# Attention up-projection in three fp32r products per slab instead of one fp32 product, and one x tile scaled by two engines

## What was changed

`upA` takes its slabs through the same splitting as the others (32 units become 24; four more splits for GpSimd, four for VectorE, eight for ScalarE), and multiplies the high and the rest of each head's transposed attention output in three fp32r products. ScalarE writes the high part of each head (`yaT_hi`), VectorE the rest (`yaT_lo`); for the last head ScalarE writes the high part straight from PSUM, and only the third product of each half waits for the rest. The eighth x tile is scaled in halves by VectorE and ScalarE, and the second half's transposes wait for the tiles that they read. The whole table `AT` is laid out anew: nearly every entry moves, by up to some hundred tenths of a unit, a few by more; what computes what is otherwise as before. Of `AT`, a few lines are shown.

```diff
--- before.py
+++ after.py
@@ -96,133 +96,134 @@
 AT = {
...
-    "PE x": [540, 560, 630, 640, 650, 680, 710, 720],
-    "PE vec": [830],
+    "PE x": [520, 530, 600, 630, 640, 650, 680, 710],
+    "PE vec": [920],
...
-    "ACT yA_last": [11378],
+    "ACT yA_last": [11313],
...
+    "DVE ya_lo": [10986, 11048, 11243, 11316],
...
 }
@@ -296,8 +297,8 @@
         elif name == "yB":
             add(name, "yB", None, 2, 1)
         elif name in ("upA", "upB"):
-            add(name, "up", 0 if name == "upA" else 1, 32 if name == "upA" else 24, 2,
-                [(name, k, half * HALF) for k in range(HEADS) for half in range(2)], late_split=name == "upB")
+            add(name, "up", 0 if name == "upA" else 1, 24, 2,
+                [(name, k, half * HALF) for k in range(HEADS) for half in range(2)], late_split=True)
         elif name == "ab":
             add("ab", "ab", None, 32, 2)
         elif name == "qB":
@@ -357,6 +358,8 @@
         scope = ExitStack()
         ybT_hi = sb(scope, "ybT_hi", [P, HEADS, P], F32R)
         ybT_lo = sb(scope, "ybT_lo", [P, HEADS, P], F32R)
+        yaT_hi = sb(scope, "yaT_hi", [P, HEADS, P], F32R)
+        yaT_lo = sb(scope, "yaT_lo", [P, HEADS, P], F32R)
         scope.close()
         w_raw = sb(ctx, "w_raw", [P, RAW_RING, HALF])
         w_hi = sb(ctx, "w_hi", [P, SPLIT_RING, HALF], F32R)
@@ -534,7 +537,7 @@
         coef_ready, pc_ready, l_ready = sig("coef_ready", 2), sig("pc_ready"), sig("l_ready", 4)
 
         gated_b, gated, m_ready, mT_mm, mT_ready, sum_ready = sig("gated_b"), sig("gated"), sig("m_ready"), sig("mT_mm"), sig("mT_ready"), sig("sum_ready")
-        out_mm, yA_last_mm, yA_last = sig("out_mm"), sig("yA_last_mm"), sig("yA_last")
+        out_mm, yA_last_mm, ya_hi_ready, ya_lo_ready = sig("out_mm"), sig("yA_last_mm"), sig("ya_hi_ready"), sig("ya_lo_ready")
 
 
         N_CONSTS, N_UNITS = 10, 5
@@ -896,6 +899,9 @@
             round_h(6)
             split_hi(5)
             round_h(7)
+            act.wait_ge(row_r_ready.sem, row_r_ready.at(7))
+            act.wait_ge(row_sq_act.sem, row_sq_act.at(SQ_ACT.index(7)))
+            act.activation(x_in[:, 7, HALF:DM], x_in[:, 7, HALF:DM], ACT.Copy, scale=row_r[:, 7:8]).then_inc(x_scaled_act.sem, 1)
             for n in range(NK, NK + 4):
                 round_h(n)
             for s in range(6, 8):
@@ -1206,6 +1212,8 @@
                 elif what == "yA":
                     bank = bank_filled(JOBS[f"yA{arg}"].banks[0])
                     act.activation(yT[:, 0, arg, :], bank[:, 0:P], ACT.Copy).then_inc(bank_free.sem, 1)
+                    act.wait_ge(bank_free.sem, bank_free.at(JOBS[f"yA{arg}"].banks[0]))
+                    act.activation(yaT_hi[:, arg, :], yT[:, 0, arg, :], ACT.Copy).then_inc(ya_hi_ready.sem, 1)
                 elif what == "yB":
                     bank = bank_filled(JOBS["yB"].banks[0])
                     act.activation(yT[:, 1, :, :], four(bank), ACT.Copy).then_inc(bank_free.sem, 1)
@@ -1233,7 +1241,7 @@
                 elif what == "yA_last":
                     act.wait_ge(bank_done.sem, bank_done.at(JOBS["upA"].banks[0] - 1))
                     act.wait_ge(yA_last_mm.sem, 1)
-                    act.activation(yT[:, 0, HEADS - 1, :], PS[:, 4, 0:P], ACT.Copy).then_inc(yA_last.sem, 1)
+                    act.activation(yaT_hi[:, HEADS - 1, :], PS[:, 4, 0:P], ACT.Copy).then_inc(ya_hi_ready.sem, 1)
 
             levels = [(p, n) for p in range(PAIRS) for n in (1, 2, 3)]
             events = in_order(
@@ -1267,9 +1275,13 @@
 
             def rest_of_x(n):
 
-                pe.wait_ge(x_scaled.sem, x_scaled.at(NT - 1))
+                pe.wait_ge(x_scaled.sem, x_scaled.at(6))
                 pe.wait_ge(h_lo_ready.sem, h_lo_ready.at(n - 4))
                 for t in range(4):
+                    if n == NK and t == 3:
+                        pe.wait_ge(x_scaled.sem, x_scaled.at(7))
+                    if n == NK + 4 and t == 3:
+                        pe.wait_ge(x_scaled_act.sem, x_scaled_act.at(2))
                     mm = transpose_x(n, t)
                 mm.then_inc(xT_ready.sem, 1)
 
@@ -1481,32 +1493,29 @@
 
             def up(job):
 
+                rows_hi, rows_lo = (yaT_hi, yaT_lo) if job.arg == 0 else (ybT_hi, ybT_lo)
                 if job.arg == 1:
                     pe.wait_ge(yb_lo_ready.sem, 1)
                 for k in range(HEADS):
                     if job.arg == 0 and k < HEADS - 1:
-                        pe.wait_ge(bank_free.sem, bank_free.at(JOBS[f"yA{k}"].banks[0]))
+                        pe.wait_ge(ya_lo_ready.sem, ya_lo_ready.at(k))
                     elif job.arg == 0:
                         pe.wait_ge(mx_ready.sem, 2 * HEADS)
                         pe.wait_ge(ya_ready.sem, ya_ready.at(k))
                         pe.transpose(PS[:, 4, 0:P], y_own[:, 0, k * P:(k + 1) * P], ident[:, :]).then_inc(yA_last_mm.sem, 1)
-                        pe.wait_ge(yA_last.sem, 1)
+                        pe.wait_ge(ya_hi_ready.sem, ya_hi_ready.at(k))
                     for half in range(2):
                         if k == 0:
                             bank_for(job.banks[half])
                         bank, s = PS[:, bank_of(job.banks[half]), :], job.slabs[2 * k + half]
-                        if job.arg == 1:
-                            hi, lo = late_slab(s)
-                            for i, (rows, part) in enumerate([(ybT_hi, hi), (ybT_hi, lo), (ybT_lo, hi)]):
-                                mm = pe.matmul(bank, rows[:, k, :], part, start=k == 0 and i == 0, stop=k == HEADS - 1 and i == 2)
-                                if i == 2:
-                                    mm.then_inc((bank_done if k == HEADS - 1 else w_used).sem, 1)
-                                yield
-                        else:
-                            mm = pe.matmul(bank, yT[:, 0, k, :], raw_slab(s), start=k == 0, stop=k == HEADS - 1)
-                            mm.then_inc((bank_done if k == HEADS - 1 else w_used).sem, 1)
-                            for _ in range(4):
-                                yield
+                        hi, lo = late_slab(s)
+                        for i, (rows, part) in enumerate([(rows_hi, hi), (rows_hi, lo), (rows_lo, hi)]):
+                            if job.arg == 0 and k == HEADS - 1 and i == 2:
+                                pe.wait_ge(ya_lo_ready.sem, ya_lo_ready.at(k))
+                            mm = pe.matmul(bank, rows[:, k, :], part, start=k == 0 and i == 0, stop=k == HEADS - 1 and i == 2)
+                            if i == 2:
+                                mm.then_inc((bank_done if k == HEADS - 1 else w_used).sem, 1)
+                            yield
 
             main, done = fill(), [0]
 
@@ -1767,7 +1776,7 @@
 
             def scale_rows(t):
                 dve.wait_ge(row_r_ready.sem, row_r_ready.at(t))
-                if t in (2, 3):
+                if t in (2, 3, 7):
                     dve.tensor_scalar(x_in[:, t, 0:HALF], x_in[:, t, 0:HALF], row_r[:, t:t + 1], None, ALU.mult).then_inc(x_scaled.sem, 1)
                     return
                 dve.tensor_scalar(x_in[:, t, :], x_in[:, t, :], row_r[:, t:t + 1], None, ALU.mult).then_inc(x_scaled.sem, 1)
@@ -2010,6 +2019,12 @@
                 dve.scalar_tensor_tensor(out=y_own[:, 0, cols], in0=o_raw[:, h, :], scalar=o_r[:, 1, h:h + 1], in1=z[:, 0, cols],
                                          op0=ALU.mult, op1=ALU.mult).then_inc(ya_ready.sem, 1)
 
+            def rest_of_ya(h):
+
+                dve.wait_ge(ya_hi_ready.sem, ya_hi_ready.at(h))
+                rows = yT[:, 0, h, :] if h < HEADS - 1 else PS[:, 4, 0:P]
+                dve.tensor_tensor(yaT_lo[:, h, :], rows, yaT_hi[:, h, :].bitcast(F32), ALU.subtract).then_inc(ya_lo_ready.sem, 1)
+
             def gate_b(half):
 
                 dve.wait_ge(bank_free.sem, bank_free.at(max(JOBS["upB"].banks[half], JOBS["gate2"].banks[0], JOBS["gate3"].banks[0])))
@@ -2041,7 +2056,7 @@
                 {"gate_a": lambda: gate_a(arg), "merge": lambda: merge(arg), "mT_lo": lambda: rest_of_merged(arg), "delta_gated": delta_gated, "tap": lambda: conv_tap(*arg), "silu": lambda: conv_silu(*arg), "log_decays": log_decays, "decay_sums": decay_sums,
                  "kp_w": lambda: kp_weights(arg), "s": lambda: s_means(arg), "s_scale": lambda: s_scale(arg),
                  "z": lambda: z_silu(arg), "max": lambda: maxima(arg), "combine": lambda: combine(arg), "lengths": lambda: length_sums(arg),
-                 "a_mean": lambda: a_means(arg), "a_rows": lambda: a_rows(arg), "gate_b": lambda: gate_b(arg),
+                 "a_mean": lambda: a_means(arg), "a_rows": lambda: a_rows(arg), "gate_b": lambda: gate_b(arg), "ya_lo": lambda: rest_of_ya(arg),
                  "diff": lambda: differences(arg), "gm": lambda: decay_weights(arg), "tri": lambda: diagonals(arg), "U": lambda: triangle(arg),
```

(110 more changed lines are left out.)

## What the kernel has to compute

```python
def rms_norm(x, w):
    y = x * lax.rsqrt(jnp.mean(x * x, axis=-1, keepdims=True) + EPS)
    return y * w

# x: (1, 1024, 1024); W_in: 1024 x 6152; W_up_da, W_up_gdn: 512 x 1024; W_out: 1024 x 1024, all float32
h = rms_norm(x, norm_w)
qa, ka, va, za, qb, kb, vb, zb, ab, bb, gate = split(h @ w_in)
ya = diff_attention(qa, ka, va, ...) * silu(za)          # 4 heads of 128 value channels: 512 wide
yb = rms_norm(gated_deltanet(qb, kb, vb, ab, bb, ...)) * silu(zb)   # 4 heads of 128: 512 wide
gates = sigmoid(gate)                                    # (S, 2, 1024)
merged = gates[:, 0] * (ya @ w_up_da) + gates[:, 1] * (yb @ w_up_gdn)
x = x + merged @ w_out
```

## Baseline

| what | value |
|---|---|
| median of 3 runs | 383.64 us (382.13 to 385.83) |
| profiled execution | 385.59 us, its span 383.8 us (core 7) |
| spans of the eight cores | 375.9 to 383.8 us |
| mean granted clock of the cores | 0.994 to 0.999 |
| PE busy | 364.1 us (95%) |
| DVE / ACT / POOL busy | 274.1 / 237.0 / 96.4 us |
| chain that ended last | PE 78%, DMA 10%, DVE 5%, ACT 3% |

### Its profile

How to read it: one execution, slowest core, us unless ns; L and a number is a source line. 1 busy time by engine, 2 the same in 40 slices (tenths; PEclk the granted TensorE clock), 3 DMA queues, 4 the chain that set the end, 5 groups by cost and what they waited for, 6 DMA issues and landing times.

```text
span 383.8 us, 7413 instructions; the slowest of 8 cores (375.9 to 383.8 us)
## 1 busy us (share of the span) xinstructions
PE 364.1 (95%) x2696; PEld 287.3 (75%) x2696; DVE 274.1 (71%) x688; ACT 237.0 (62%) x543; POOL 96.4 (25%) x89
## 2 busy tenths in 40 slices
PE   1899999999899999999999999999999998999986
PEld 1687668877787778888887888878888755688655
DVE  2666894658699988699884676745654179998674
ACT  2865751684485668885667646166744486987660
POOL 3553010030000001400311301313012365564652
PEclk9999989999999999999999999999999999999999
DMA  7965460555748343125582423341796377768881
GB/s 209 270 183 112 84 111 0 111 84 76 134 108 222 94 82 62 27 56 117 83 207 64 79 60 83 67 98 35 159 236 206 74 258 219 218 174 264 261 233 55
DMA packets 27307, 50.62 MB, mean 132 GB/s; under 512 B 3760, under 2 KB 4232, under 8 KB 27272
## 3 DMA queue, kind: packets, MB, share of 16 engines
q1 hardware_dynamic: 26056, 48.04, 49.2%
q10 hardware_dynamic: 1216, 2.12, 4.1%
HBM read 49.61 MB, written 0.54 MB: 131 GB/s over the span
## 4 chain that ended last, share of the span: by engine, by line
PE 78%; DMA 10%; DVE 5%; ACT 3%; SPq 2%; issue 1%; ACTq 0%; DVEq 0%
PE PS L1353 8%; PE PS L1357 8%; PE PS L1355 8%; PE PS L1412 6%; PE PS L1335 5%; PE PS L1333 5%; PE PS L1337 5%; DMA kv<-in_x 4%; DMA grow<-g_dram 4%; PE PS L1402 3%; PE PS L1694 2%; PE PS L1377 2%; PE PS L1604 2%; PE PS L1461 2%; DMA w_late<-in_w_in 2%; PE PS L1610 2%
## 5 line engine op out<-in xcount | busy, mean ns | idle before, releaser
L1981 DVE TENSOR_TENSOR w_lo<-w_raw,w_hi 128x512 fp32r<-128x512 f32 x56 | 39.1, 700 | 20.4 <-ACT w_hi L848 20.3
L848 ACT ACTIVATE w_hi<-w_raw 128x512 fp32r<-128x512 f32 x62 | 38.4, 629 | 22.4 <-PE PS L1357 17.1
L758 POOL TENSOR_TENSOR w_late_lo<-w_late,w_late_hi 128x512 fp32r<-128x512 f32 x28 | 40.2, 1457 | 34.2 <-ACT w_late_hi L856 34.2
L1353 PE MATMUL PS<-w_hi,h_hi 128*128 128x512 f32 x112 | 45.2, 404 | 0.0
L1355 PE MATMUL PS<-w_lo,h_hi 128*128 128x512 f32 x112 | 44.4, 396 | 0.0
L1357 PE MATMUL PS<-w_hi,h_lo 128*128 128x512 f32 x112 | 44.3, 395 | 0.0
L1846 DVE SCALAR_TENSOR_TENSOR kv<-pre,half_conv,kv 128x512 f32<-128x512 f32 x48 | 35.5, 746 | 2.0 <-ACT kv L949 1.6
L856 ACT ACTIVATE w_late_hi<-w_late 128x512 fp32r<-128x512 f32 x56 | 32.0, 624 | 6.4 <-DMA w_late<-in_w_in 5.7
L1987 DVE TENSOR_TENSOR w_late_lo<-w_late,w_late_hi 128x512 fp32r<-128x512 f32 x28 | 28.3, 1033 | 6.7 <-ACT w_late_hi L856 6.7
L825 POOL TENSOR_TENSOR s_r<-s_ss,neg_half 128x8 f32<-128x8 f32 x9 | 15.1, 1678 | 69.3 <-DVE s_ss L1927 69.1
L1337 PE MATMUL PS<-h_hi,w_lo 128*128 128x512 f32 x76 | 30.5, 402 | 0.0
(11 more groups left out here) (320 smaller groups left out, 901.4 us busy)
## 6 DMA issues: line engine op xcount, KB each, us to landing
w_raw<-in_w_in SPq DMA_DIRECT2D x92, 256.0 KB, 4.0
w_late<-in_w_in SPq DMA_DIRECT2D x18, 512.0 KB, 5.8
kv<-in_x SPq DMA_DIRECT2D x8, 512.0 KB, 9.2
w_late<-in_w_out SPq DMA_DIRECT2D x8, 512.0 KB, 5.4
grow<-g_dram ACTq DMA_DIRECT2D x8, 256.0 KB, 5.1
w_late<-in_w_up_gdn SPq DMA_DIRECT2D x4, 512.0 KB, 7.0
w_late<-in_w_up_da SPq DMA_DIRECT2D x4, 512.0 KB, 6.1
key_mask<-in_mask SPq DMA_DIRECT2D x1, 512.0 KB, 6.4
```

Of the source, the lines that this page charges most:

```text
L758: pool.tensor_tensor(late_lo(s), place, late_hi(m).bitcast(F32), ALU.subtract).then_inc(late_lo_ready.sem, 1)
L848: act.activation(hi, place, ACT.Copy).then_inc(w_hi_ready.sem, 1)
L1353: pe.matmul(bank, h_hi[:, k, toks], hi, start=k == 0, stop=False)
L1981: dve.tensor_tensor(lo, slab_place(s)[0], hi.bitcast(F32), ALU.subtract).then_inc(w_lo_ready.sem, 1)
```

## Forecast, written ahead of the run

TensorE was taken to bound the kernel, unbroken up to the attention up-projection on the chain ending last. Sum: 383.6 - 1.5 (products) - 0.7 (start) + 0.3 (splits) = 381.7, say 381.6 us; range 378.8 to 385.0.

## On the chip

Slower: a run takes 1.1% more time than it did.

| kernel | median | ratio to before, 95% interval |
|---|---|---|
| before | 384.45 us | |
| changed | 388.65 us | 1.0114 (1.009 to 1.0138) |

What follows compares the result with a forecast made beforehand.

Steps and rivals of the forecast that it cites:

- New order as chance: All engines' lists: the new order may bring or cost about 1 us by chance; not counted in the sum.
- Price of the products: Attention up-projection: three fp32r products cost 0.68 us against 0.86 us for one fp32; saves 1.1 plus 0.6, together 1.7 us.
- Wait for the head's output: Attention up-projection: last head's gated output, written at 364.13, comes after the shortened products end at 363.9; perhaps 0.2 us lost.
- Price of the splits: Tail, ScalarE, VectorE and GpSimd: eight more splits cost 0.3 us, as the slabs are wanted only from 360 us on.
- The strongest way to slower: Tail: splits before softmax and gate work delay the last head, TensorE stands 3 us more; 385.5 us; slower by over 1% 0.09.
- The start: Start, eighth x tile: half its scaling goes to ScalarE, closing TensorE's wait; 0.7 us gained, which carries through.

## Afterwards

### Why the prediction was wrong

**Outcome.** 381.6 us was forecast, with a range to 385.0 us; the changed kernel took 388.65 us against 384.45 us before, a ratio of 1.0114. The main cause of the longer time is the new order of the fixed lists, most of all in the middle of the kernel, between the transposes of x and the end of the recurrence, where the change alters no product. With the old places put back from the start to the end of the recurrence, and all else of the change kept, the kernel took 384.99 us, a ratio of 1.0038 instead of 1.0114. So these places cost about 2.9 us (0.0076 of 384 us; 1.4 to 4.4 us by the two intervals). The second cause is the tail, 2.4 us longer where 1.2 us was to be gained. Set against the forecast the tail missed by more, 3.6 us, and about 1.0 us of that is again the new places. With the new places alone, the old products and no added splits, two executions took 389.01 and 390.33 us, no less than the changed kernel.

**New order as chance (put at nothing in the sum).** The forecast gave the new order of all lists about 1 us either way. It cost three times that in the middle, and about 1 us more in the tail. The cost in the middle is not all of one kind. Without their time at the lower clock, the cores' mean for this stage was 262.4 to 263.0 us in four kernels with the new places and 260.3 to 260.9 us in four with the old ones. Waiting explains part: TensorE stood still in the middle for 2.8 us on average of the cores, against 1.5 us with the old places put back and 2.0 us before. One such wait can be named: about 0.5 us for a block of V, on every core, because the small product that it comes from stands only 1.2 us of products ahead of its user, where it had stood 3.5 us ahead. The lower clock is the other part. With the new places 18% of the cores had a mean granted clock under 0.993 in an execution, with the old ones put back 2%, before 3 to 5%. The slowest core lost 3.7 us to the lower level in place of 1.5 us, but without any such loss the slowest cores would still be 1.7 of their 3.2 us apart, so the clock is about half. In one spell the clock was 0.50 from 130 to 140 us, after a pause of 0.98 us within a run of small products. The Trainium skill, TensorE: Matmul & The Clock Gate, Terms, puts the penalty of throttled time at that time multiplied by one minus the clock's share; by that rule the 13.65 us at half clock in the middle of this core (10.24 us here, 3.41 us near 55 us) cost 6.8 us. The trace agrees within the spread of the cores: its middle was 268.3 us, and 261.5 us without it, beside 261.0 to 264.2 us for the other seven treated alike. Why the clock falls on one core and not on the next, and where the rest of the middle's time goes, was not settled: the runs show the link between places and spells, not its mechanism.

**Price of the products (right in kind, mis-sized).** The forecast was 0.86 us for an fp32 product and 0.68 us for three in fp32r, and the steps of 0.23 us are there in the trace. It took 1.1 us from the first six slabs and 0.6 us from the last two. On core 3 the first six went from 5.15 us to about 4.7 us (361.14 to some 365.9) and not to 4.1 us, because the chain broke once for a rest, which cost 0.4 us with the slower start behind it. The last two went from 1.98 to 1.66 us, each to the end of its last row. The forecast 0.6 us set a duration that includes the last row's end against steps from start to start; at its own prices two slabs save 0.36 us. Together some 0.8 us of the 1.7 us came.

**Wait for the head's output (the mechanism was named, the wrong head and size).** The forecast saw 0.2 us for the last head. The larger wait was ahead of the products: 1.44 us for the third head's output, which had not been waited for before. Together the waits from there to the first merged rows rose from 0.75 to 2.84 us. The sum of squares of that head was ready on ScalarE at 352.5 us, and VectorE took it up at 358.2 us, behind two splits, a scaling, half of a merge step and two of the new rests.

**Price of the splits (mis-sized).** The forecast gave them 0.3 us, since the slabs are wanted only from 360 us on. But VectorE and GpSimd keep one fixed order, and the head statistics stand in the same lists. VectorE was busy for 19.65 of the 20 us between 340 and 360 us on core 3, where it had been busy for 16.19 us in the 20 us of the kernel before that start 4.5 us earlier, at the same point of the work:

```profile
340.00:360.00 20.00, 19.46 (x116) 16.20 (x114) 19.65 (x37) 16.93 (x40) 13.43 (x13) 1.00 0.74 221
...
335.50:355.50 20.00, 20.00 (x122) 17.27 (x121) 16.19 (x34) 14.63 (x38) 11.49 (x10) 1.00 0.85 265
```

VectorE's work is also longer beside GpSimd's: the same split took 0.68 us between two pieces of GpSimd and 1.77 us beside one. The Trainium skill, SBUF — State Buffer, the part on its two separate sides, says that a VectorE operation with two inputs in SBUF and a GpSimd operation that reads SBUF exclude each other for a whole instruction. These splits are of that kind, and the durations here agree with it, though no run took GpSimd's work away alone. With the low parts of the eight slabs left out (their eight operations made on 8 of 512 columns) the tail was 80.4 us against 81.5 us. With the old fp32 products under the new order it was 80.1 us, and 79.1 us before. So about 1.0 us of the tail's 2.4 us comes with the new places and 1.4 us with the new work, by one execution of each.

**The strongest way to slower (came true, with a chance too small).** The forecast described it well: splits ahead of softmax and gate work and a late head, 385.5 us in all, and over 387.5 us if the new order adds waits elsewhere. With the old places ahead of the tail the kernel took 384.99 us, about the first figure, and with the new ones 388.65 us, beyond the second. The aside was the larger part, and slower by over 1% had been given 0.09.

**The start (right in kind).** With the eighth tile in halves the wait for it fell from 0.76 to 0.17 us on average of the cores, where 0.7 us was to close. The last transpose of x came 0.7 us earlier by the median of the cores, but 0.2 us of that is one product put behind it. In the six other kernels that had this edit it came 0.3 to 1.1 us earlier, in one execution each.

**Could the order alone save the change?** Not shown. Moving the statistics of the last two heads ahead of the splits took the wait for the third head away, but put the rest of that head behind the fourth head's output; TensorE then waited 4.8 us and ran on at the lower clock, and the kernel took 395.5 us. Two hand-made layouts of the tail on the old table took 391.45 and 389.55 us, each with its wait moved to another place. All of them kept the full load, so it stays open whether a better layout exists.

### What to carry to other kernels

A change that lays out anew the fixed order of every engine is two changes; forecast the new order as a term with a wide range of its own, even in stages whose work is untouched, and time it alone. When the cheaper product needs more preparation, price the preparation on the engine whose list also holds the critical chain, at the duration it has beside its neighbours and not at the one it has alone. Where the time is that of the slowest of eight cores, a spell that hits each core rarely counts for more than its average: here the mean loss per core rose from 0.9 to 1.6 us, that of the slowest core from 1.5 to 3.7 us.

### What was not expected of the hardware

- A pause of 0.98 us inside one run of 32 x 32 products, with no wait that the profile shows, on one core, and shorter ones or none there on the others; in the changed kernel such pauses reached 1.0 us near 127 and 202 us.
- In a tail with a long wait the clock fell: with 4.8 us of waiting from 364.1 us on, the granted clock was 0.63 and 0.69 in the stretches of 5 us from 365 to 375 us, and the products behind the wait started 0.43 us apart instead of 0.23 us, so that the wait cost more than its length.
- One split of 128 x 512 on VectorE took 0.68 to 1.77 us, the long ones beside a piece of GpSimd, and the half tile of x (128 x 512) 1.51 us on VectorE while ScalarE took 0.72 us for the other half.
